# Sixteen weight-cast copies issued in the second tile's slots, where eight stood in the first tile and eight in the second

**Trace summary.** How to read it: one execution, slowest core, us unless ns; L and a number is a source line. 1 busy time by engine, 2 the same in 40 slices (tenths; PEclk the granted TensorE clock), 3 DMA queues, 4 the chain that set the end, 5 groups by cost and what they waited for, 6 DMA issues and landing times.

```text
span 1915.0 us, 32416 instructions; the slowest of 8 cores (1861.7 to 1915.0 us)
## 1 busy us (share of the span) xinstructions
PE 1480.0 (77%) x10050; PEld 782.4 (41%) x10050; DVE 1022.3 (53%) x1650; ACT 863.4 (45%) x1665; POOL 542.0 (28%) x748
## 2 busy tenths in 40 slices
PE   2486999868567878958777878867786888888885
PEld 1243545434233444435333444434443334445543
DVE  2534667546236777712236667733346567754333
ACT  2444565523124666635214666633334556643421
POOL 3012133411222324410112323443311223444311
PEclk9788999979788999989888999988988889999988
DMA  9297576863435879569796554377753644348854
GB/s 181 58 167 136 110 145 114 150 176 120 137 110 114 141 122 132 133 162 202 176 215 144 101 95 88 87 213 203 219 163 97 133 88 89 89 138 260 239 180 176
DMA packets 129814, 277.79 MB, mean 145 GB/s; under 512 B 14560, under 2 KB 87584, under 8 KB 110432
## 3 DMA queue, kind: packets, MB, share of 16 engines
q0 software_dynamic: 32320, 187.25, 48.8%
q1 hardware_dynamic: 97328, 88.47, 15.3%
HBM read 359.71 MB, written 55.02 MB: 217 GB/s over the span
## 4 chain that ended last, share of the span: by engine, by line
PE 40%; DMA 23%; DVE 12%; issue 11%; ACT 7%; SPq 4%; POOL 1%; DVEq 1%; ACTq 0%; POOLq 0%
PE psb L102 34%; DMA ssm_s<-s_h0n 6%; PE psb L101 3%; SPq L152 3%; DVE cacc L130 3%; DMA slab<-ck 3%; PE psb L105 3%; DMA slab<-wcat 2%; DMA A_bc<-alog 2%; DMA s_h0n<-sts 2%; DVE t L120 2%; DMA slab<-cv 1%; DMA s_stc<-stc 1%; DMA pool_s<-stg 1%; ACT E L117 1%
## 5 line engine op out<-in xcount | busy, mean ns | idle before, releaser
L102 PE MATMUL psb<-hT,slab 128*128 128x512 bf16 x2560 | 612.0, 391 | 37.8 <-ACT stg L117 15.0
L102 PEld LDWEIGHTS psb<-hT,slab 128*128 128x128 bf16 x2560 | 251.1, 100 | 336.9 <-issue 77.1
L130 DVE SCALAR_TENSOR_TENSOR cacc<-cext,cwT,cacc 128x512 f32<-128x512 f32 x288 | 233.1, 816 | 27.5 <-ACT cext L117 6.6
L120 POOL TENSOR_TENSOR xdd<-xdt,ecd 128x512 bf16<-128x512 bf16 x64 | 69.6, 1087 | 371.2 <-DVE xdt L120 261.0
L102 PE MATMUL psb<-slab,hT 128*128 128x512 bf16 x512 | 126.7, 397 | 37.7 <-DMA slab<-wcat 29.0
L130 DVE SCALAR_TENSOR_TENSOR MT<-E,CBm 128x512 bf16<-128x512 f32 x128 | 102.8, 814 | 94.1 <-ACT E L117 92.3
L117 ACT ACTIVATE gt<-psb 128x512 f32<-128x512 f32 x96 | 56.5, 597 | 210.6 <-PE psb L102 210.6
L102 PE MATMUL psb<-ysT,slab 128*128 128x512 bf16 x512 | 119.3, 391 | 3.5 <-DMA slab<-wb 3.4
L117 ACT ACTIVATE cacc<-psb,cbT,cwT 128x512 f32<-128x512 f32 x96 | 74.9, 780 | 84.0 <-PE psb L102 77.6
L120 DVE TENSOR_TENSOR s_h0n<-s_h0n,psb 128x512 f32<-128x512 f32 x64 | 42.9, 685 | 116.4 <-POOL s_h0n L120 61.4
L120 POOL TENSOR_TENSOR s_h0n<-s_h0n,s_cdg 128x512 f32<-128x512 f32 x64 | 68.2, 1073 | 113.5 <-ACT s_h0b L117 113.4
(11 more groups left out here) (328 smaller groups left out, 2804.3 us busy)
## 6 DMA issues: line engine op xcount, KB each, us to landing
slab<-wcat POOLq DMA_DIRECT2D x84, 1024.0 KB, 12.2
slab<-wb POOLq DMA_DIRECT2D x62, 1024.0 KB, 8.1
wb<-wcat POOLq DMA_DIRECT2D x16, 1024.0 KB, 14.2
s_h0n<-sts SPq DMA_DIRECT2D x64, 256.0 KB, 5.1
ssm_s<-s_h0n SPq DMA_DIRECT2D x64, 256.0 KB, 6.2
xt<-xp SPq DMA_DIRECT2D x22, 512.0 KB, 8.5
slab<-ck POOLq DMA_DIRECT2D x8, 1024.0 KB, 15.0
slab<-cv POOLq DMA_DIRECT2D x8, 1024.0 KB, 13.2
```

The source lines that it names most:

```text
L102: return self.e.matmul(out, lhsT=lhsT, rhs=rhs, start=start, stop=stop)
L120: return Dry() if self.e is None else self.e.tensor_tensor(out=out, in0=in0, in1=in1, op=op)
L130: return Dry() if self.e is None else self.e.scalar_tensor_tensor(out=out, in0=in0, scalar=scalar, in1=in1, op0=op0, op1=op1)
```

**Starting point.**

| what | value |
|---|---|
| time, median of 3 runs | 1910.16 us (1908.92 to 1918.39) |
| profiled execution: its time, and its span on the slowest core | 1916.73 us, 1915.0 us |
| TensorE matmul busy | 1480.0 us (77%) |
| VectorE / ScalarE / GpSimd busy | 1022.3 / 863.4 / 542.0 us |
| DMA queue of GpSimd (q0): 187.25 MB | 48.8% of the 16 DMA engines' span |
| DMA queue q1: 88.47 MB | 15.3% |
| chain that ended last | TensorE 40%, DMA 23%, VectorE 12%, issue 11%, ScalarE 7% |
| median time from issue to landing: slab from f32 / slab from bf16 / cast | 12.2 / 8.1 / 14.2 us |

**Task.**

```python
D_MODEL, SEQ, BATCH, DEC_BATCH, DEC_SEQ = 1024, 2048, 8, 128, 8
h = _rmsnorm(x, norm_w)
proj = jnp.einsum('bld,de->ble', h, w_in)              # 12320 columns
u_pool, z_pool, z_ssd, xbc, dt_raw, q, z_att, gate_logits = jnp.split(proj, _split_points(), axis=-1)
...                                                     # causal pooling; conv + chunked SSD scan; attention to 256 memory tokens
gates = jax.nn.sigmoid(gate_logits).reshape(b, L, 3, D_MODEL)
merged = (gates[:, :, 0] * (y_pool @ w_pool_out)
          + gates[:, :, 1] * (y_ssd @ w_ssd_out)
          + gates[:, :, 2] * (y_att @ w_att_out))
x_out = x + merged @ w_out                              # then a final RMSNorm
```

**Patch.** All 16 rows are cast in the second tile, one in each of its slots, in the order 0 to 15; the first tile casts none. In the first tile (`key[1]` is 0) all merge and seam slabs, rows 8 to 15 too, are loaded from f32.

```diff
@@ load_slabs
                 row_ = SLABS.index(key[0]) - 18 if key[0] != "M" else -1
-                if row_ >= 0 and (key[1] or row_ >= 8):
+                if row_ >= 0 and key[1]:
                     src, row = wb_d, row_
                     e.wait_ge(*at("wb%d_out" % (row % 2), row))
@@ cast_slab
-        order = list(range(8, 16)) + list(range(8))
-        n = order.index(row)
-        if n >= 2:
-            e.wait_ge(*at("wb%d_out" % (order[n - 2] % 2), order[n - 2]))
+        if row >= 2:
+            e.wait_ge(*at("wb%d_out" % (row % 2), row - 2))
         e.dma(wb_d.a(row * 128 * 4096, [1, 4096]), wcat_d.a((22 + row) * 128 * 4096, [1, 4096])).then_inc(*mark("wb%d_out" % (row % 2), row, by=16))
@@ pool_slot
-        if t == 0 and s % 2 == 0:
-            cast_slab(e, 8 + s // 2)
-        if t == 1 and s < 12 and s % 3 < 2:
-            cast_slab(e, s // 3 * 2 + s % 3)
+        if t == 1:
+            cast_slab(e, s)
```

**Estimate beforehand.** TensorE was taken to lead in both scans, with the second scan's slab queue nearly full. The terms summed as 1910 + 22 - 12 + 2 = 1922 us, with a range of 1896 to 1948 us.

**After the run.** Slower: a run takes 1.6% more time than it did.

The changed kernel is slower: 1.0159 times the kernel before, with a 95% interval of 1.0117 to 1.0200. On 1910 us that is about 30 us (0.0159 x 1910). In runs taken side by side the medians are 1950.26 us (6 runs from 1940.03 us) and 1916.99 us (6 runs from 1908.92 us); in some runs the cores of one die have a lower clock and are some per cent slower, so the ratio leaves such runs out, and a profile that caught one is read on its other cores. The profiled execution took 1945.44 us, its slowest core (core 1) 1943.9 us.

The account below looks back on a forecast made before the run.

Parts of the forecast that it names:

- The cost: Second tile's scan: eight more casts want about 54 us, some 31 us is free, so about 22 us should not fit.
- free room: Second scan, slab queue: 82.7% of 210 us held, so only 15%, some 31 us, is free for added casts.
- The price of a cast: Second scan, 600 to 810 us: 174 us for 15 slabs, 8 casts and 3 bf16 slabs, an estimated 6.7 us each.
- GpSimd's own waits: Second scan: GpSimd waits in each slot for the cast two before, so reaches its scan work later; no separate size.
- the second merge would not absorb the backlog: Second merge: it waits on slabs as well, so it won't take the backlog for nothing; no separate size.
- The saving: First scan: 12 of 29 us back from two TensorE waits, 15.0 us on a staging buffer, 13.7 us on a state load.
- The f32 reloads of the first merge and seam: Six and two slabs land some 4 us later, with the DMA half idle there; given 2 us.
- The way to the other side: Queue share overstates load, four-slab prefetch absorbs casts, first tile regains most of 29 us: about 1886 us; over 0.5% faster 0.21.

**Why it was slower, as forecast, and by more than forecast.**

The main cause: eight more casts in the second tile's scan and merge made the loads there land later, and TensorE waited for them. With the change these two stages went from 444.0 to 494.8 us (medians of the cores), and TensorE's waits that end on a DMA from 53.4 to 88.9 us; with the eight casts left out and all else as changed, the stages took 441.4 us and the kernel 0.993 of the time before. Both kernels moved 156 GB/s there, so whole casts cost what their bytes take at that rate. The first tile gave back about 19 us. What remains is the measured 1.0159 times, some 30 us.

The forecast was 1922 us, 12 us slower, with a range of 1896 to 1948 us. Its direction and its mechanism held: casts and slabs share a queue that was nearly full in the second scan, and the second merge, which waits on slabs too, took none of the backlog for nothing. The sizes were off, and the errors of cost and saving partly cancel: 28 us too little cost, 7 us too little saving. That the measured 1.0159, about 1940 us, lies within the range owes something to this luck.

- The cost, set at 22 us, measured 50. It was put together from eight casts at 6.7 us of queue time each, 54 us, less the 15% of the second scan in which the DMA was not busy, 31 us, booked as free room. The price of a cast held: in the kernel before, the packets of eight casts took 58.0 us (core 3), 7.2 us each. The step that failed was the free room. Packets held GpSimd's queue for 321 us of second scan and merge before and for 415 us after (medians of the cores), 94 us more. On core 3, 58 us of this are eight more casts at the old price, and some 36 us are packets taking longer on average: a cast packet 4.10 us in place of 3.62, a slab packet of 8 KB 0.67 us in place of 0.60. From 600 to 810 us the busy share went from 82.7% to 99.2% and the bytes written from 28.31 to only 28.67 MB. The room was not all imaginary: casts cut to half their size cost 19 us, whole ones 53.
- GpSimd's own waits were named as part of the cost. They exist (21.0 us, casts that wait for the one two places before), but with casts that wait for the one four places before they vanish, and second scan and merge still take 489.1 us against 494.8 us. TensorE did stand behind them, once on each core for 10.3 to 14.1 us; without them its waits on DMA in the second scan rose from 25.5 to 34.8 us. They were one way in which the full queue reached TensorE, and worth about 6 us by themselves.
- That the second merge would not absorb the backlog was right: it grew by 20 us (196.6 to 217.0), and TensorE's waits for the `ck` half of the memory cache went from 22.7 to 42.4 us on core 3. The last casts were issued right ahead of those loads.
- The saving, 12 us of two waits (15.0 us on a staging buffer and 13.7 us on a sample state load), measured 19. The wait on the staging buffer went whole, on all six cores that had it at length (9.5 to 20.1 us), and was all of the saving: the two cores that waited at most 1.2 us took 233.2 and 234.8 us for their first scan before, as long as the cores of the changed kernel; the wait on the sample state load was not shortened at all (13.7 to 18.1 us). The stores that held the buffer run on another queue. With the casts put in other slots of the same scan the wait moved with them, from 183 to 236 us on core 3. The Trainium skill, on the page "DMA: Bandwidth & Descriptors" in the section "Issuing engines are not separate DMA queues", says that DMAs started by different engines run on the same 16 DMA engines and interleave; this trace agrees, with the 17.57 us that ScalarE waited on such a store beside the casts.
- The f32 reloads of the first merge and seam, set at 2 us, are too small to be measured: the first merge is 1 us longer where the casts are left out and 7.5 us in the changed kernel, on cores that differ by up to 18 us among themselves, and the reloads alone cost 0.4% with an interval from 0 to 0.8%.
- The way to the other side, in which the prefetch of four slabs absorbs the casts and the kernel gets faster, did not happen: with the casts in, second scan and merge grew by 50 us.

The price of the same eight casts depends on where they stand. In the first scan they cost one wait, about 19 us, and nothing on two of eight cores; in the first merge they cost about 36 us (241.9 against 206.1 us with the reloads alone), in the second tile 50. What each of these stages waits for is shown; a rule that would give the three prices beforehand is not. Nor is it shown whether a cast costs by its bytes or by the length of its packets, since the half-size casts changed both.

**What to carry to other kernels.**

Do not book the idle part of a DMA busy share as free. In the second scan, at a share of 0.85, added casts made the packets slower on average. Price added traffic by its bytes over the rate that the stage already moves, and take that as the upper end: it gave 53 us for eight whole casts in second scan and merge, where TensorE waited 53 us for DMA already, and 50 were measured against the kernel before. It gave too much elsewhere: 27 us for half-size casts, where 19 were measured, and 62 us (8.39 MB at the 135 GB/s of the kernel before) in the first scan and in the first merge, where 19 and 36 were measured. Look, too, whether the next stage also waits on loads. A low share is no promise either: in the first merge, with about half of the DMA time idle, the small transfers on which TensorE waits landed later beside the casts. If work may be moved among stages, run the kernel once without that work: this prices it in its old place and in its new one.

**What the runs showed of the hardware.**

- What GpSimd's queue moved did not rise with its busy share: 28.31 MB at 82.7% and 28.67 MB at 99.2% in stretches of 210 us of the same stage (core 3).
- A cast from HBM to HBM of 1024 KB took 14.6 us to land with eight in the second scan and merge, and 22.9 us with sixteen; the f32 slab loads beside them went from 15.6 to 20.3 us (core 3).
- Such a cast, contiguous at both ends, went as 32 packets of 32 KB, of 3.62 us each with eight casts in these stages and 4.10 us with sixteen; cut to half its columns it went as 128 packets of 4 KB, of 0.51 us each. The slabs' packets of 8 KB took 0.60 us with eight casts and 0.67 us with sixteen (means, core 3).
- Some small transfers on the other queue land later beside large casts: with the casts in the first merge the median landing of the 128 KB transfers to `sxd` was 18.8 us against 3.0 us in the changed kernel, which has none there, and of the 256 KB loads of `s_xin` 19.0 against 8.0 us; that of the 192 KB loads of `s_stc` did not change (9.9 against 10.0 us; core 3, 335 to 590 us).
